# Transposing tile 1 at one point of the gate, and regrouping the waits and VectorE work around it

## The diff under test

On TensorE, both halves of tile 1 are transposed ahead of k-step 4 of the second part of tile 0's gate, where they stood ahead of k-steps 5 and 7; and the gate of tiles 1 to 5 waits for both halves of x3T before its first k-step, where it waited for the second half ahead of k-step 4. On VectorE, the first low half of tile 0 comes after three splits of the gate's weights instead of one, and the second after one more; in the loop over tiles, the low parts of tile 2 and the sum of pick 4 come after the output of tile 0. On the queue of SyncE, the residual rows of tiles 4 and 5 are fetched directly after those of tile 3, ahead of pick 3, where they came after pick 4.

```diff
--- before.py
+++ after.py
@@ -727,16 +727,14 @@
             pick(2)
             sp.wait_ge(d_hot, TILES)
             sp.dma_start(gain[:], gains[2]).then_inc(gain_ld, 16)
-            x2_again(3)
+            for i in range(3, TILES):
+                x2_again(i)
             sp.wait_ge(d_x3, 4)
             pick(3)
             for i in range(TILES):
                 if i + 4 < len(PICKS):
                     sp.wait_ge(d_x3, 2 * (i + 3))
                     pick(i + 4)
-                if i == 0:
-                    for j in range(4, TILES):
-                        x2_again(j)
                 dst = y_prompt[tk(i)] if i < PROMPT_TILES else y_sample[tk(i - PROMPT_TILES)]
                 for q, (_, c0, c1) in enumerate(PIECES[i]):
                     sp.wait_ge(d_out, 2 * i + q + 1)
@@ -1830,12 +1828,12 @@
             actT_lo(LAST)
             x3_first(0)
             x3_first(1)
-            moe_lo((LAST + 1, 0))
-            x3T_lo(0, (0,))
-            for g in range(1, 3):
+            for g in range(3):
                 moe_lo((LAST + 1, g))
-            x3T_lo(0, (1,))
-            for g in range(3, FIN_UNITS):
+            for half in range(2):
+                x3T_lo(0, (half,))
+                moe_lo((LAST + 1, 3 + half))
+            for g in range(5, FIN_UNITS):
                 moe_lo((LAST + 1, g))
             x3(1)
             x3T_lo(1)
@@ -1844,9 +1842,8 @@
             for i in range(TILES):
                 ple_gain(i)
                 if i == 0:
-                    x3T_lo(2)
                     x3(3)
-                    x3(4)
+                if i == 0:
                     dve.wait_ge(g_es, 1)
                 for q, (_, c0, c1) in enumerate(PIECES[i]):
                     c = slice(c0, c1)
@@ -1858,9 +1855,9 @@
                                                   op0=ALU.mult, op1=ALU.mult))
                     dve.tensor_tensor(outb[:, c], outb[:, c], x2[i][:, c],
                                       ALU.add).then_inc(d_out, 1)
-                if 0 < i < TILES - 2:
+                if i + 2 < TILES:
                     x3T_lo(i + 2)
-                if 0 < i < len(PICKS) - 4:
+                if i + 4 < len(PICKS):
                     x3(i + 4)
 
 
@@ -2270,8 +2267,8 @@
             down(LAST)
 
 
-            def turn_x3(i, halves=(0, 1)):
-                for half in halves:
+            def turn_x3(i):
+                for half in range(2):
                     pe.wait_ge(d_x3, 2 * PICK_OF[i] + half + 1)
                     pe.wait_ge(d_x3t, 2 * (i - 1) + half + 1)
                     turn(bank[6 + half], x2[i], 4, pe_x3, 4 * half)
@@ -2296,15 +2293,15 @@
                 b, c0, c1 = PIECES[i][q]
                 half, c = c0 // N, slice(c0 % N, c0 % N + c1 - c0)
                 if half == 0:
-                    pe.wait_ge(d_x3t, 2 * i + 1)
+                    pe.wait_ge(d_x3t, 2 * i + (2 if i else 1))
                 if i >= 2:
                     pe.wait_ge(a_g2, 2 * (i - 1) + 2 if q == 2 else 2 * (i - 2) + q + 1)
                 for k in range(KD):
                     g = 4 * half + k // 2
-                    if i == 0 and half == 1 and k in (5, 7):
-                        turn_x3(1, (k // 2 - 2,))
-                    if half == 0 and k == 4:
-                        pe.wait_ge(d_x3t, 2 * i + 2)
+                    if i == 0 and half == 1 and k == 4:
+                        turn_x3(1)
+                    if i == 0 and half == 0 and k == 4:
+                        pe.wait_ge(d_x3t, 2)
                     if i == 0 and k % 2 == 0:
                         pe.wait_ge(lo_done, MOE0 + AT[LAST + 1, g] + 1)
                     w = W[:, WSLOT[LAST + 1, g]]
```

## The program it belongs to

```python
    x = x + jnp.concatenate([o_att, o_conv], axis=-1) @ w_out[i]
    h = rmsnorm(x, norm_ffn[i])
    x = x + hier_moe(h, w_group[i], b_group[i], w_erouter[i], b_erouter[i], w_gate_up[i], w_down[i])
    e = rmsnorm(p[i] @ w_ple_proj[i], ple_norm[i])
    x = x + jax.nn.sigmoid(x @ w_ple_gate[i]) * e
```

## The kernel as it stood

| what | value |
|---|---|
| median of 3 runs | 618.98 us (618.36 to 619.54) |
| the profiled execution | 619.54 us, span 617.7 us |
| PE (TensorE matmuls) busy | 606.9 us, 98% of the span |
| DVE (VectorE) busy | 410.9 us, 67% |
| ACT (ScalarE) busy | 337.4 us, 55% |
| share of PE in the chain that ended last | 91% |

### One profiled run, no edit

The page is one execution under the profiler, slowest core; times in us unless marked ns, Lnnn a source line. Parts: engine busy times, 40 slices in busy tenths (PEclk is TensorE's granted clock), DMA queues, the critical chain, the costliest instruction groups (busy, mean ns, idle before and its releaser), DMA issues.

```text
span 617.7 us, 8603 instructions
## 1 busy us (share of the span) xinstructions
PE 606.9 (98%) x3120; PEld 494.9 (80%) x3120; DVE 410.9 (67%) x765; ACT 337.4 (55%) x607; POOL 59.2 (10%) x78
## 2 busy tenths in 40 slices
PE   9999999999999999999999999999999999999997
PEld 5878888888887787878878887678888888778886
DVE  5522356253543466566677798899999999588873
ACT  6762222231313475564555475789999998861211
POOL 0010000000000000101001112331211211210000
PEclk9999999999999999999999999999999999999999
DMA  8933305231221513123133775999999999675611
GB/s 327 380 108 146 102 2 178 95 99 34 69 69 34 172 42 137 45 93 101 42 132 104 255 223 198 396 378 396 410 411 412 410 412 388 252 301 214 221 53 69
DMA packets 37019, 122.13 MB, mean 198 GB/s; under 512 B 5673, under 2 KB 6569, under 8 KB 36945
## 3 DMA queue, kind: packets, MB, share of 16 engines
q1 hardware_dynamic: 31120, 108.38, 47.7%
q0 software_dynamic: 4896, 12.59, 5.3%
q10 hardware_dynamic: 960, 0.61, 0.4%
HBM read 108.94 MB, written 18.91 MB: 207 GB/s over the span
## 4 chain that ended last, share of the span: by engine, by line
PE 91%; DVE 3%; DMA 2%; ACT 2%; issue 1%; SPq 0%; POOLq 0%; DVEq 0%; POOL 0%
PE bank L490 25%; PE bank L492 24%; PE bank L491 24%; PE bank L1872 7%; PE bank L1899 3%; PE bank L1918 3%; PE bank L1880 2%; PE bank L2039 1%; PE bank L2197 1%; DMA moe_rows<-moe_y,slot_row 1%; DMA pick<-moe_rows 1%; ACT s L935 1%; PE bank L1949 1%; DMA moe_x<-h_rows,slot_token 1%; DVE s L1356 0%
## 5 line engine op out<-in xcount | busy, mean ns | idle before, releaser
L490 PE MATMUL bank<-w_split,h_T_prompt 128*128 128x512 f32 x191 | 76.2, 399 | 0.0
L492 PE MATMUL bank<-w_split,h_T_prompt 128*128 128x512 f32 x191 | 74.5, 390 | 0.0
L491 PE MATMUL bank<-w_split,h_T_prompt 128*128 128x512 f32 x191 | 74.4, 390 | 0.0
L485 DVE TENSOR_TENSOR w_split<-w_raw,w_split 128x1024 fp32r<-128x1024 f32 x33 | 40.3, 1221 | 40.9 <-ACT w_split L480 40.8
L490 PE MATMUL bank<-w_split,moe_xT 128*128 128x512 f32 x120 | 48.4, 404 | 0.0
L492 PE MATMUL bank<-w_split,moe_xT 128*128 128x512 f32 x120 | 47.0, 391 | 0.0
L491 PE MATMUL bank<-w_split,moe_xT 128*128 128x512 f32 x120 | 46.8, 390 | 0.0
L490 PEld LDWEIGHTS bank<-w_split,h_T_prompt 128*128 128x128 f32 x191 | 36.0, 189 | 8.4 <-issue 1.6
L935 ACT ACTIVATE s<-s,mn 128x512 f32<-128x512 f32 (+1 forms) x48 | 30.9, 645 | 21.5 <-DVE mn L1356 21.5
L492 PEld LDWEIGHTS bank<-w_split,h_T_prompt 128*128 128x128 f32 x191 | 35.8, 188 | 7.7
L491 PEld LDWEIGHTS bank<-w_split,h_T_prompt 128*128 128x128 f32 x191 | 35.9, 188 | 7.0
(11 more groups left out here) (304 smaller groups left out, 1411.4 us busy)
## 6 DMA issues: line engine op xcount, KB each, us to landing
w_raw<-in_w_moe SPq DMA_DIRECT2D x32, 512.0 KB, 14.2
w_raw_room<-in_w_moe SPq DMA_DIRECT2D x30, 512.0 KB, 16.4
w_raw_more<-in_w_moe SPq DMA_DIRECT2D x30, 512.0 KB, 16.8
w_raw<-in_w_in SPq DMA_DIRECT2D x23, 512.0 KB, 5.5
pick<-moe_rows SPq DMA_DIRECT2D x12, 512.0 KB, 4.9
w_raw<-in_w_out SPq DMA_DIRECT2D x8, 512.0 KB, 3.5
toep<-bias_table SPq DMA_DIRECT2D x4, 896.0 KB, 8.7
x_row<-in_x SPq DMA_DIRECT2D x6, 512.0 KB, 9.4
```

The lines of the kernel that those rows point to most:

```text
L485: nc.vector.tensor_tensor(W[:, u % WS, 1], raw(u)[0], f(W[:, u % WS, 0]), ALU.subtract).then_inc(lo_done, 1)
L490: nc.tensor.matmul(out, hi, whi, start=first, stop=False)
L491: nc.tensor.matmul(out, lo, whi, start=False, stop=False)
L492: return nc.tensor.matmul(out, hi, wlo, start=False, stop=last)
```

## Forecast, written ahead of the run

TensorE was taken to bound the last stage. Nine matmuls more after tile 1's transposes (2.06 us), less 0.41 us for the earlier transpose, gave net +1.65 us and a forecast of 620.7 us, between 619.8 and 622.0.

## Measured

The edit cost 0.56% of the run time.

The kernel after took 622.0 us (median of 6 runs, 621.29 to 623.24), the kernel before 618.95 us in as many (618.19 to 619.6): 3.05 us more. Over all 15 runs of the kernel after on record the median is 622.5 us (620.65 to 624.64), which fits the recorded ratio of 1.0056 (95% interval 1.0040 to 1.0073); the six alone give 1.0049. The profiled execution of the kernel after took 623.15 us, in the upper part of its runs, against 619.54 us for that of the kernel before.

The account below looks back on a forecast made before the run.

Parts of the forecast that it names:

- Slower, by the transposes: TensorE, tile 1's transposes: twelve matmuls left instead of three, 2.06 us, less 0.41 us, net +1.65 us; slower had chance 0.72.
- The late start of the gate vanishes: Tile 0's gate starts some half a microsecond later behind two splits; this vanishes in TensorE's wait for tile 1's half 0.
- No stall at tile 2: Tile 2's low half on VectorE ends at 568.8, before TensorE asks at 569.1, with tile 0's repeated sum at 561.7.
- the premise that no wait of TensorE shows from tile 1 on: Last stage: TensorE bounds it, so the end moves by whatever the change adds or saves before tile 1.
- A late pick would add up to 1 us: Pick 3, behind 1 MB of earlier fetches: landing late, it could stall TensorE at tile 2 by up to 1 us.
- Waiting for both low halves costs nothing: TensorE, gate of tiles 1 to 5: both low halves are ready before it asks, so the wait adds 0 us.

## Looking back

### Why the prediction was wrong, and what made the kernel slower

Main cause: in the changed kernel TensorE could not begin tile 2's part of the gate before 570.86, 1.69 us after it was ready to. It waited there for the low parts of tile 2's operand, which VectorE makes. On VectorE these now stood behind tile 0's second sum and output, and that sum stood behind its picked rows (pick 3), which took 2.6 us longer from issue to landing, as 1 MB of residual rows had been fetched ahead of them. Either link put back alone takes this wait away: with the residual rows fetched late again the kernel took 620.12 us, with VectorE's old order in the loop over tiles 620.3 us (618.6 us for the kernel before in the runs beside them), against 622.0 us for the changed kernel (618.95 before). What stays in both, 1.5 to 1.7 us, is the price of transposing tile 1 in one place: in this stretch TensorE waits there only ahead of those transposes, and that edit alone, in the kernel before, took it from 618.6 to 620.47 us.

Point by point:

- **Slower, by the transposes: right in size, but not what sets the end.** The forecast was +1.65 us: both halves of tile 1 are transposed ahead of twelve matmuls instead of being spread between them, so TensorE stands still until the second half is summed. In the traces the next tile's transpose came 1.70 us later, and this edit alone cost 1.87 us. In the whole change, though, that delay lies ahead of the wait at tile 2 and is not on the chain that ended last: with the transposes back in their two places the kernel was no faster (623.9 us). It would have been slower than before without this cost too, by a path that the forecast held to be free. (A slip on the way: the six matmuls that stood between the halves are two k-steps, not two units of the weights.)
- **The late start of the gate vanishes: right.** Counted from tile 1's sum the gate began 1.2 us later, where half a microsecond was forecast; its first matmul waited 0.74 us. The wait ahead of tile 1's first transpose took this up: it was 0.39 us, against 0.97 us with the transposes moved and the gate's start left alone, while tile 1's sum began no later.
- **No stall at tile 2: wrong, and this is the step that failed.** With it fails the premise that no wait of TensorE shows from tile 1 on. The forecast put tile 0's second sum at 561.7 and the end of tile 2's low parts at 568.8, 0.3 us ahead of TensorE's request at 569.1. The request was well placed (570.86 - 1.69 = 569.17), and so were the steps between: the low parts ended 6.96 us after the sum began (570.80 - 563.84), where 7.1 us were forecast. The sum began at 563.84, 2.1 us late. The 1 MB ahead of it was sized right (2.5 us at 412 GB/s, and the sum started 2.5 us earlier without it), so the base was wrong. The forecast does not say where its base comes from; 561.7 less 2.5 us is 559.2, which is where the load of the transfer path fell in the kernel before. But there the second of pick 3's two transfers, issued at about 554.4, landed only near 561.4: the two had a median of 6.0 us from issue to landing and the first 5.0 us, so the second had 7.0 us. A margin of 0.3 us was too small to say "no stall" with a start placed 2 us too early.
- **"A late pick would add up to 1 us": too small.** It added 1.69 us of waiting. The range ended at 622.0 us, where the median of six runs fell; that of all 15 runs, 622.5 us, lies beyond it.
- **Waiting for both low halves costs nothing: not so for tile 2, by the trace.** There the low halves were the last to come, and the first of them was ready about 0.6 us before the second. An estimate from these rows is that the old wait, for one half at first, would have saved about 0.6 of the 1.69 us; no run tried it.

The two costs do not simply add. With the transposes back in their two places, and the rest as changed, the kernel took 623.9 us (618.6 before) rather than less: nothing on the way to the start of tile 2's gate needs those transposes early, so TensorE only reached the wait sooner. It stood still for 3.60 us instead of 1.69 us, and the granted clock went from 1.00 to 0.50. With VectorE's changed order and the wait for both low halves kept, but fetches and transposes as before, the wait was 1.02 us and the kernel took 619.76 us (618.5 before).

The rows of the profiled executions give 3.7 us up to the transpose of tile 3, and their times differ by 3.6 us, where the medians of six runs differ by 3.05 us. How the wait varied among the other runs no trace shows, but their mean granted clocks differ: 4 of the 15 runs of the changed kernel had 0.996 or 0.997 (median 623.3 us), the others 0.999 or 1.0 (median 622.3 us).

The Trainium skill's page "DMA: Bandwidth & Descriptors", section "Queues, rings and completion order", says that each DMA engine consumes descriptors in ring order. The traces fit this: pick 3, issued after the extra 1 MB, took 2.6 us longer to land, about the 2.5 us which 1 MB takes at 412 GB/s.

### What to carry to other kernels

When work is reordered on an engine that is not the bottleneck, follow the one result that the bottleneck waits for through every item that now stands ahead of it, back to the transfers, and take a transfer's landing from its issue-to-landing time, not from where the load of the transfer path drops. Treat a margin of a few tenths of a microsecond as a likely stall. And undoing one of two waits in series may show nothing, or worse, while the other still sets the moment at which the engine goes on.

### What the runs showed of the hardware that was not expected

With the transposes back in their two places and the rest as changed, a wait of 3.60 us left TensorE at a granted clock of 0.50 (1.2 of 2.4 GHz) from about 569.7 to 573.1, worked out from mean clocks of 0.67 in 569.5 to 570 and 0.79 in 573 to 573.2. In the profiled executions with waits of 1.02 and 1.69 us in the same place it stayed at 1.00. The first seven matmuls after the wait then took 3.21 us instead of the 1.89 us of the changed kernel, so the wait cost 1.32 us more than its own length. The Trainium skill's page "TensorE: Matmul & The Clock Gate", Part 1, lists 1.2 GHz and 2.4 GHz as two states of the clock gate; the trace agrees, with 0.50 in 570 to 573 and 1.00 up to 569.5 and again from 574.

A profiled execution does not stand for every run here. All five runs with the transposes alone put back had a mean granted clock of 0.995 to 0.997, and so had 4 of the 15 runs of the changed kernel, one of 11 with the fetches put back (622.28 us, its slowest) and one of 7 with the transposes moved and nothing else (622.46 us, its slowest). Apart from the profiled run with the transposes put back, these runs have no trace, so where in them the clock fell was not seen; no run of the kernel before was below 0.999.
